# Forget gates' sums added by VectorE, and a chunk mask written instead of multiplied in

**Trace summary.** One profiled execution on the slowest core, in us unless ns is written; L12 is line 12 of the kernel. 1 busy time (PEld: TensorE's weight loads), 2 busy tenths in 40 slices (PEclk: granted clock), 3 DMA queues, 4 the chain that ended last, 5 costly groups with the idle time before them and its releaser, 6 DMA issues.

```text
span 1780.7 us, 22817 instructions
## 1 busy us (share of the span) xinstructions
PE 1624.3 (91%) x9782; PEld 1030.0 (58%) x9782; DVE 746.3 (42%) x1308; ACT 485.1 (27%) x820; POOL 155.2 (9%) x190
## 2 busy tenths in 40 slices
PE   7899999989999899998999888898989898988885
PEld 6899989989999888985333323232323232323221
DVE  5798765778885567653211111111212121212122
ACT  3445645446554435542100000000101010101001
POOL 1200001403550012010000000000000000000000
PEclk9999999999999899999999999999999999999998
DMA  8564434546665353646899999999999999999995
GB/s 187 166 205 146 131 119 123 173 132 190 190 190 181 122 177 107 230 171 238 356 424 423 422 425 423 424 423 423 424 424 424 424 423 425 424 423 425 424 424 243
DMA packets 210938, 526.45 MB, mean 296 GB/s; under 512 B 18745, under 2 KB 136414, under 8 KB 178062
## 3 DMA queue, kind: packets, MB, share of 16 engines
q1 hardware_dynamic: 207104, 519.34, 75.6%
q0 software_dynamic: 3184, 5.37, 1.6%
q10 hardware_dynamic: 542, 0.21, 0.0%
HBM read 523.24 MB, written 1.61 MB: 295 GB/s over the span
## 4 chain that ended last, share of the span: by engine, by line
PE 56%; DMA 36%; DVE 5%; ACT 2%; issue 1%; SPq 0%; POOL 0%; ACTq 0%; DVEq 0%
PE bank L594 55%; DMA slot_ring<-in_w_down 13%; DMA slot_memx<-in_w_down 8%; DMA slot_late<-in_w_down 5%; DMA slot_high<-in_w_down 4%; DMA slot_late<-in_w_gu 2%; DVE slot_ring_r L1856 1%; DMA slot_last<-in_w_gu 1%; DMA slot_high<-in_w_gu 1%; DMA slot_ring<-in_w_in 1%; PE bank L1105 1%; ACT high_r L1441 0%; DVE rstd L1895 0%; DVE rot_tmp L2256 0%; DVE x_sb L1864 0%
## 5 line engine op out<-in xcount | busy, mean ns | idle before, releaser
L594 PE MATMUL bank<-h_hi_r,high_r 128*128 128x256 f32 x1000 | 286.4, 286 | 3.6 <-DVE h_lo_r L1856 3.6
L1856 DVE TENSOR_TENSOR slot_ring_r<-slot_ring,high_r 128x1024 fp32r<-128x1024 f32 x198 | 244.9, 1279 | 97.4 <-ACT high_r L1441 95.0
L594 PE MATMUL bank<-h_lo_r,high_r 128*128 128x256 f32 x1000 | 284.3, 284 | 0.0
L594 PE MATMUL bank<-h_hi_r,slot_ring_r 128*128 128x256 f32 x952 | 270.4, 284 | 0.0
L1860 DVE TENSOR_SCALAR ga<-bank 128x512 f32<-128x512 f32 x32 | 22.1, 692 | 583.8 <-PE bank L594 583.8
L1441 ACT ACTIVATE high_r<-slot_ring 128x1024 fp32r<-128x1024 f32 x198 | 198.0, 1052 | 73.0 <-PE bank L594 47.0
L594 PEld LDWEIGHTS bank<-h_hi_r,high_r 128*128 128x128 f32 x1000 | 192.1, 192 | 5.6 <-DVE h_lo_r L1856 4.3
L594 PEld LDWEIGHTS bank<-h_lo_r,high_r 128*128 128x128 f32 x1000 | 192.4, 192 | 0.1
L1441 ACT ACTIVATE th_e<-ga 128x512 f32<-128x512 f32 x32 | 20.2, 630 | 619.7 <-DVE ga L1860 619.7
L594 PEld LDWEIGHTS bank<-h_hi_r,slot_ring_r 128*128 128x128 f32 x952 | 183.4, 193 | 0.0
L594 PE MATMUL bank<-slot_ring,xg 128*64 128x512 f32 x528 | 124.3, 603 | 12.1 <-DMA slot_ring<-in_w_gu 12.1
(11 more groups left out here) (413 smaller groups left out, 2925.9 us busy)
## 6 DMA issues: line engine op xcount, KB each, us to landing
slot_ring<-in_w_gu SPq DMA_DIRECT2D x66, 1024.0 KB, 22.1
slot_high<-in_w_gu SPq DMA_DIRECT2D x50, 1024.0 KB, 22.1
slot_ring<-in_w_down SPq DMA_DIRECT2D x49, 1024.0 KB, 22.7
slot_last<-in_w_gu SPq DMA_DIRECT2D x38, 1024.0 KB, 22.2
slot_ring<-in_w_in SPq DMA_DIRECT2D x36, 1024.0 KB, 5.0
slot_late<-in_w_gu SPq DMA_DIRECT2D x32, 1024.0 KB, 22.1
slot_high<-in_w_down SPq DMA_DIRECT2D x25, 1024.0 KB, 23.3
slot_ring<-in_w_up SPq DMA_DIRECT2D x44, 512.0 KB, 4.6
```

Of the source, the lines that this page charges most:

```text
L594: return e.matmul(o, lhs, rhs, start=start, stop=stop, skip_group_check=True)
L1856: return e.tensor_tensor(o, i, j, op)
```

**Timings so far.**

| what | before |
|---|---|
| time, median of 3 runs (lowest, highest) | 1783.1 us (1780.71, 1783.13) |
| profiled execution: time, span | 1782.5 us, 1780.7 us |
| mean granted TensorE clock over the span | 0.98 |
| busy over the span: TensorE, VectorE, ScalarE, GpSimd | 1624.3, 746.3, 485.1, 155.2 us |
| attention, 166 to 184 us: TensorE, VectorE busy, clock | 18.00, 13.39 us, 1.00 |
| attention, 202 to 220 us: TensorE, VectorE busy, clock | 18.00, 13.77 us, 1.00 |
| attention, 220 to 238 us: TensorE, VectorE busy, clock | 18.00, 12.68 us, 0.91 |
| differential scores, 662 to 679 us: TensorE, VectorE busy, clock | 17.00, 9.81 us, 1.00 |
| memory traffic in the experts' stage | about 424 GB/s |

**Reference program.**

```python
# forgetting attention, per head: F is the running sum of log(sigmoid(forget gate))
scores[q, k] = (q . k) * HEAD_DIM ** -0.5 + F[q] - F[k]     # for k <= q, else masked
# differential attention, per block of 128 queries
q_chunk = (q0 + jnp.arange(Q_BLOCK)) // CHUNK
k_chunk = jnp.arange(kend) // CHUNK
mask = k_chunk[None, :] <= q_chunk[:, None]
p = jax.nn.softmax(jnp.where(mask, s, -jnp.inf), axis=-1)
a = p[:, :, 0] - lam * p[:, :, 1]
```

**Modification.** The forget sums are no longer added by a product. TensorE transposes the sums once into columns (forget_cols, one column per head and block of queries), and VectorE moves them out of the bank. The negated sums go once to DRAM; for each head GpSimd loads them back as a row spread over 128 partitions (two buffers in turn) and adds the causal triangle to two of the row's three parts. VectorE's addition, which moved the scores out of the bank with the mask, becomes one with three operands: bank, column, row. In the differential attention the product of the identity and the mask is gone; VectorE writes -1e30 over the unseen part (64 partitions, two pieces of 64 columns) of each bank before it takes the maxima. The mask chunk1 leaves the constants; four small constants move ahead in their order, and two sets of buffers of two-row operands and their two memsets go.

```diff
@@ -717,6 +715,12 @@
             project(("qa", 1), hs, h_of("ln1_g"), (act, ("qa", 1)))
             forget_gate()
             ka_and_va()
+            banks.take(q, "forget columns")
+            q.wait_ge(*dve["forget rows"])
+            for t in range(TT):
+                m = e.transpose(bank("forget columns")[:, t * FOX_H:(t + 1) * FOX_H], zz[:, t * P:(t + 1) * P], ident[0:FOX_H, 0:FOX_H])
+            m.then_inc(*pe.step("forget columns"))
+            banks.give("forget columns", (dve, "forget columns"))
...
@@ -741,11 +745,8 @@
                     qt, kt = qc[r, pair, :], kc[r, pair, :]
                     q.wait_ge(*act["qc", 1])
                     q.wait_ge(*dve["kc", 1])
-                    q.wait_ge(*fox_in["fox"])
                 for c, qs, ks in ((PARTS[0], slice(128, 256), slice(0, 256)), (PARTS[1], slice(0, 128), slice(0, 128))):
-                    m = matmul(b[:, c], qt[:, qs], kt[:, ks], True, kind != "fox")
-                    if kind == "fox":
-                        m = matmul(b[:, c], fox_pair(fox_l, n)[:, qs], fox_pair(fox_rt, n)[:, ks], False, True)
+                    m = matmul(b[:, c], qt[:, qs], kt[:, ks], True, True)
                 m.then_inc(*pe.step(*name))
                 banks.give(name, (dve, ("biased", kind, n)))
 
@@ -900,10 +901,8 @@
                     banks.take(q, name)
                     q.wait_ge(*dve["rotated", "uq", head])
                     q.wait_ge(*dve["rotated", "uk", head])
-                    for c, qs, ks, cs in ((PARTS[0], slice(128, 256), slice(0, 256), slice(0, 256)),
-                                          (PARTS[1], slice(0, 128), slice(0, 128), slice(128, 256))):
-                        matmul(bank(name)[:, c], uq[r, head, qs], uk[r, head, ks], True, False)
-                        last = matmul(bank(name)[:, c], ident, C("chunk1")[:, cs], False, True)
+                    for c, qs, ks in ((PARTS[0], slice(128, 256), slice(0, 256)), (PARTS[1], slice(0, 128), slice(0, 128))):
+                        last = matmul(bank(name)[:, c], uq[r, head, qs], uk[r, head, ks], True, True)
                     last.then_inc(*pe.step(*name))
                     banks.give(name, (act, ("dexp", head, m)))
...
@@ -1315,10 +1314,23 @@
                 e.dma_start(diag_dram[i * SWA_H:(i + 1) * SWA_H, :, :],
                             diag_sb[i].rearrange("h (o m) -> h o m", o=1).broadcast_to([SWA_H, COPIES, TOEP])).then_inc(*diag_out.step("diag"))
             q.wait_ge(*dve["forget rows"])
-            for n in range(FOX_H):
-                e.dma_start(fox_pair(fox_l, n)[0:1, :], zz[n:n + 1, :]).then_inc(*fox_in.step("fox"))
-            for n in range(FOX_H):
-                e.dma_start(fox_pair(fox_rt, n)[1:2, :], ez[n:n + 1, :]).then_inc(*fox_in.step("fox"))
+            e.dma_start(fox_dram, ez).then_inc(*fox_out.step("fox"))
+
+            def fox_rows(n):
+
+                row = fox_row[n % 2]
+                if n >= 2:
+                    q.wait_ge(*dve["biased", FOX, n - 2])
+                q.wait_ge(*fox_out["fox"])
+                for c, w in ((0, S), (S, P)):
+                    e.dma_start(row[:, c:c + w], fox_dram[n:n + 1, 0:w].broadcast_to([P, w])).then_inc(*fox_ins[n % 2].step("fox", n))
+                q.wait_ge(*fox_ins[n % 2]["fox", n])
+                if n:
+                    q.wait_ge(*pool["fox", n - 1])
+                masked = row[:, P:3 * P].rearrange("p (c k) -> p c k", c=2)
+                e.tensor_tensor(masked, masked, C("causal")[:, P:2 * P].rearrange("p (c k) -> p c k", c=1).broadcast_to([P, 2, P]),
+                                ALU.add).then_inc(*pool.step("fox", n))
+
             q.wait_ge(*diag_out["diag"])
             q.wait_ge(*pe["x", 3])
             for n in range(16):
@@ -1329,6 +1341,13 @@
                 src = bass.AP(diag_dram.tensor, head * COPIES * TOEP + P - 1,
                               [[TOEP - 16, 8], [TOEP - 1, 16], [1, S]])
                 e.dma_start(toep[n % 8], src).then_inc(*toep_in[n % 8].step("toep", n))
+                if n == 7:
+                    fox_rows(0)
+                    fox_rows(1)
+                elif n >= 9 and n % 2:
+                    fox_rows(n // 2 - 2)
+            fox_rows(FOX_H - 2)
+            fox_rows(FOX_H - 1)
...
@@ -1984,8 +2003,6 @@
             ts(zz, bank("forget")[0:FOX_H, 0:S], bfg[:, 0:1], ALU.add).then_inc(*dve.step("forget"))
             own()
             stt(ez, zz, -1.0, zz, ALU.mult, ALU.max).then_inc(*dve.step("forget abs"))
-            e.memset(fox_l, 1.0).then_inc(*dve.step())
-            e.memset(fox_rt, 1.0).then_inc(*dve.step())
             q.wait_ge(*act["forget log"])
             stt(ez, zz, 0.0, ez, ALU.min, ALU.subtract).then_inc(*dve.step())
             own()
@@ -1996,6 +2013,7 @@
             ahead(("ka", 0))
             evac(("ka",), ka, bank(("ka", 0))[:, 0:S], ("ka", 0))
             conv_step(3)
+            evac(("forget columns",), forget_cols, bank("forget columns")[:, 0:TT * FOX_H], ("forget columns",))
             conv_step(4)
...
@@ -2011,14 +2029,20 @@
 
                 b, nm, sc = bank(("scores", kind, n)), stat_of(kind, n)[:, 0:2], score[kind]
                 i = 2 * n + (kind == "moba")
-                if kind != "fox":
+                if kind == "fox":
+                    q.wait_ge(*dve["forget columns"])
+                    q.wait_ge(*pool["fox", n])
+                else:
                     q.wait_ge(*toep_in[i % 8]["toep", i])
-                added = C("causal") if kind == "fox" else toep[i % 8]
                 q.wait_ge(*pe["scores", kind, n])
                 if n:
                     q.wait_ge(*pe["probs", kind, n - 1])
-                for c, cs in zip(PARTS, (slice(0, 256), slice(128, 256))):
-                    tt(sc[:, c], b[:, c], added[:, cs], ALU.add).then_inc(*dve.step("biased", kind, n))
+                for c, cs, t in zip(PARTS, (slice(0, 256), slice(128, 256)), (1, 0)):
+                    if kind == "fox":
+                        stt(sc[:, c], b[:, c], forget_cols[:, t * FOX_H + n:t * FOX_H + n + 1], fox_row[n % 2][:, c], ALU.add,
+                            ALU.add).then_inc(*dve.step("biased", kind, n))
+                    else:
+                        tt(sc[:, c], b[:, c], toep[i % 8][:, cs], ALU.add).then_inc(*dve.step("biased", kind, n))
                 own()
...
@@ -2221,6 +2245,10 @@
                 for m in range(2):
                     b, st = bank(("dscores", head, m)), stats[2 * head + m]
                     q.wait_ge(*pe["dscores", head, m])
+
+                    unseen = b[0:CHUNK, P:3 * P].rearrange("p (c k) -> p c k", c=2)[:, :, CHUNK:P]
+                    e.memset(unseen, NEG).then_inc(*dve.step())
+                    own()
```

More of the change, by code:

```diff
@@ L68, in shape_constants @@
     parts["ones"] = np.ones((P, P))
+    parts["iota2"] = np.tile(np.arange(CAP), (P, 2))
+    parts["part"] = i[:, None]
+    parts["slot"] = i[:, None] % CAP
+    parts["owners"] = np.concatenate([(i[:, None] // 64 == c) & (i[:, None] % NE == np.arange(NE)) for c in range(2)], axis=1)
     rot = np.zeros((P, P))
@@ L81, in shape_constants @@
     parts["freq"] = freq
[L82 to L85, removed]
     q, k = P + i[:, None], np.arange(S)[None, :]
     parts["causal"] = np.where(k <= q, 0.0, NEG)
-    parts["chunk1"] = np.where(k // CHUNK <= q // CHUNK, 0.0, NEG)
     inv = np.zeros((P, 4 * 16))
@@ L218, in hybrid_moe_program @@
             load_sem(n) for n in ("first", "x", "rest", "rows", "relb", "bfg", "sinks", "wfc", "lams", "wrt", "brt", "pos"))
-        diag_out, fox_in, mem_in, bias_landed, bdn_in, fg_in, out_stored = (
-            load_sem(n) for n in ("diag", "fox", "mem", "bias", "bdn", "fg", "out"))
+        diag_out, fox_out, mem_in, bias_landed, bdn_in, fg_in, out_stored = (
+            load_sem(n) for n in ("diag", "fox_out", "mem", "bias", "bdn", "fg", "out"))
+        fox_ins = [load_sem(f"fox{i}") for i in range(2)]
         x_ins = [x_in] + [load_sem(f"x{i}") for i in (1, 2, 3)]
@@ L234, in hybrid_moe_program @@
         n_const = const_cols["kept"][1]
-        CONST, COLS = 0, -(-n_const // 8) * 8
+        CONST, COLS = 0, -(-n_const // 8) * 8 + 64
         X = COLS + 4 * P
@@ L256, in hybrid_moe_program @@
         diag_dram = nc.dram_tensor("diag_dram", (BIAS_H, COPIES, TOEP), F32).ap()
+        fox_dram = nc.dram_tensor("fox_dram", (FOX_H, S), F32).ap()
         banks = Banks()
@@ L310, in hybrid_moe_program @@
         eps_col = {EPS1: small("eps1", 1), EPS2: small("eps2", 1)}
+        forget_cols = small("forget_cols", TT * FOX_H)
         FORGET = sm_at[0]
@@ L349, in hybrid_moe_program @@
         prob = {k: area(f"prob_{k}", 384) for k in KINDS}
-        fox_l, fox_rt = area("fox_l", 2 * S), area("fox_rt", 2 * S)
+        fox_row = [area(f"fox_row{i}", 384) for i in range(2)]
         diag_sb = [at(f"diag{i}", SCORE + i * TOEP, TOEP)[0:n, :] for i, n in enumerate((SWA_H, MOBA_H))]
@@ L357, in hybrid_moe_program @@
         conv_sq = glu[:, :, 0:S]
```

(7 more changed lines are left out.)

**After the run.** New time over old: 0.9969, so close to no change.

The changed kernel takes 1776.24 us (median of 20 runs, 1772.24 to 1781.16); the kernel before took 1782.41 us over 20 runs (1777.13 to 1784.2). The ratio is 0.9969, with a 95% interval of 0.9962 to 0.9976: 0.31% faster, 5.5 us by the ratio. The profiled execution took 1776.32 us, its span is 1774.5 us (1780.7 before).

The account below looks back on a forecast made before the run. TensorE was taken to set the pace where the change acts, busy without a gap in the attention stretch. The terms 8.3 - 0.3 + 2 + 1 = 11 us, taken as 10, gave 1773 us, range 1766 to 1780.

Parts of the forecast that it names:

- The mask's part: Differential attention: 8.3 us of TensorE products go, but VectorE's chain is 2.5 us behind and gets memsets; 1 us gained.
- The products' place in TensorE's queue: Attention stretch: removing the forget sums' two products frees 1.04 us of TensorE's queue per head, 8.3 us over eight heads.
- The clock: Attention stretches: clock falls after short products lose 6 us; without the two-row ones some may go, counted as 2 us.
- No new waits in the attention stage: Attention stretch: VectorE's longer addition doesn't end a TensorE wait, and no wait for GpSimd's row is expected.
- the wait for GpSimd's row: Forget heads: GpSimd makes its masked row a head or more ahead, so no wait expected; named as the strongest slowdown risk.
- buffers and weight splits: Whole kernel: some of the summed 11 us may be lost to these, so 10 us is taken.
- the addition: Forget heads: VectorE's addition stays with one more operand, perhaps 0.1 us more per head.
- The slower end that the forecast named: Forget heads: VectorE waits for GpSimd's row, 2 us a head beyond the saving, ending near 1791 us; slower had chance 0.05.
- The expert stage passes the gain on: Expert stage: bound by its weight loads, it should begin earlier by the gain, taken as 10 us, and pass it on.

Follow-up runs that it names:

- the forget part alone: The changed kernel with the chunk mask's products put back, so only the forget sums are changed; 1775.43 us, ratio 0.9964 to the kernel before.
- with this part alone: The kernel before with only the chunk mask changed, written by VectorE into the bank instead of multiplied in; 1783.73 us, ratio 1.0009 to the kernel before.

**Why the prediction was right or wrong.**

The kernel became 0.31% faster, 1776.2 us (1782.4 before) against a forecast of 1773 with a range of 1766 to 1780; the gain, 5.5 us by the ratio, is about half of the 10 that were forecast. The main cause is that the two-row products of the forget sums left the attention stage: that stage went from 148.6 to 138.4 us. With the forget part alone the kernel kept this gain (stage 138.3 us, time 0.9964 of before); with two-row products of zeros put back it lost all of it (stage 148.65 us, time 1.0020 of before). The mask's part gave nothing.

**The products' place in TensorE's queue: right mechanism, sized a little low.** The forecast was 1.04 us a head, 8.3 us in all. The forget scores and the next projection moved from 1.97 to 0.74 us apart: 1.23 us a head, 9.9 us. The forecast took the two products' own intervals; it missed that a score product also cost more while it stood between products of another row count. Of the 1.23 us, 0.65 are columns and the rest three changes of row count at about 0.2 us each, by the run with products of zeros over the scores' own 64 rows. The Trainium skill, "TensorEngine Tiling (Array Packing)", section Key Properties, says that a change of the tiling mode drains TensorE. The 0.2 us a change agree with that; that a drain is what takes them is not shown.

**The clock: right mechanism, sized low.** The forecast counted 2 us of the 6 that falls of the clock cost, since it was not sure that they would go. All went: the granted clock of the stage rose from 0.95 to 1.00. A head with a fall took 19.5 us in the kernel before, one like it without 18.0, and four of the eight, every second one, had a fall: 6 us. Products of zeros of the same columns over 2 and over 128 rows, put back into the changed kernel, gave 0.95 and 1.00, and stages of 148.65 and 142.12 us. So the falls go with the two-row products; why only every second head has one stays open. Such products are not the only cause of a fall: in the trace of the changed kernel with a longer VectorE program the clock fell once in this stage without them, 1.1 us after TensorE had waited 1.28 us for ScalarE. The Trainium skill, "TensorE: Matmul & The Clock Gate", Part 1, says that the clock follows how busy TensorE has been of late. In the stage whose clock fell four times TensorE shows as busy without a gap (148.64 of 148.64 us), so its busy column does not show the cause.

**No new waits in the attention stage: wrong.** The forecast said that VectorE's addition would not end a wait of TensorE, named the wait for GpSimd's row as the risk, and set 1 us aside for buffers and weight splits. The row was always there in time, and the addition grew by 0.12 us a head, as forecast. But TensorE, some 16 us quicker, caught up with VectorE and ScalarE in the second, third and fourth head, where the convolution's work stands too: it waited for normalised scores and for a bank under the gates' tanh, and was idle for 138.42 - 134.07 = 4.35 us; it had not been idle there before. So 9.9 + 6 became 10.2: the waits took back 4.35 us. Of the 1.3 us that are left of the difference, about 1 us may be waiting too, by an estimate: a product stands in the trace as 0.27 to 0.28 us long where the next starts 0.11 to 0.12 us after it, so each of the six waits shows about 0.16 us too short. That this part alone comes to the 10 us that the forecast gave for the whole is luck: two low terms against one left out. (The slower end that the forecast named, 2 us a head beyond what is saved, would be 1783 + 16 = 1799 us as it is worded; its 1791 goes with 2 us a head against the 8.3 saved.)

**The mask's part: the bound was right, the sign of what was left was wrong.** The forecast saw that VectorE's chain stood 2.5 us behind TensorE, took VectorE's earlier start against eight memsets of 0.3 us, and counted 1 us of gain instead of 8. Those terms held: VectorE started 1.2 us earlier after the first score, its chain of maximum, exponent, reciprocal and combination, map after map with ScalarE, took 25.67 us instead of 23.47, and the last difference was ready 26.7 us after the first score instead of 25.7. (The row that it read, at 688.52, has the transposes of the first difference; those of the last began at 689.51, 3.45 us behind VectorE.) TensorE did transpose the last difference 2.3 us earlier after the first score. The step that failed is that this would be passed on. TensorE's clock had fallen while it waited, and its next eight products took 3.42 us instead of 1.72. And the stage does not end on the transposes: ScalarE and VectorE go from the last map straight to splitting weights and then to the pool scaling, ScalarE began its last splits 0.4 us later after the first score, and the pool scaling came 0.4 us later. So the stage went from 33.7 to 34.1 us; with this part alone the kernel took 1.0009 of before (1.0000 to 1.0019).

TensorE's part shrank more than forecast, from 16.7 to 3.0 us. The mask's own products, 16 of them (32 records), held its queue for 0.63 + 0.42 us a map, 8.4 us, as forecast. The other 5.3 us came from the score products: with nothing between them, eight maps took 3.0 us, where 8 x 0.65 = 5.2 us is what their columns cost one after the other in the run with 64-row products of zeros. So the maps of the two halves of the rows overlap. The Trainium skill, "TensorEngine Tiling (Array Packing)", Key Properties, says that different tiles can run in parallel. The 3.0 us agree with it. None of this shortened the stage, which ScalarE and VectorE end.

**The expert stage passes the gain on: wrong at its end.** At the router the gain was still whole; at the end 1.9 us of it were gone. The router was reached 7.8 us earlier and the last expert's tanh 8.1 us earlier, but the end came only 6.2 us earlier in the profiled executions. VectorE jumps there over 215 instructions that aren't run. In the kernel before it then waited 1.4 us for TensorE; in the changed kernel and in five variants with a VectorE program 7 to 16 instructions longer it stood for 3.0 to 3.3 us with nothing to wait for. With 224 instructions more the 1.4 us were back. That speaks for the jump's target not being loaded; no record of a load shows it. The cost here is 1.6 to 1.9 us. The Trainium skill, "Runtime: NRT & Kernel Launch", section Instruction fetch mechanics, says that a taken branch to code outside the loaded blocks waits for a fetch. The place of the wait agrees.

By the stages the sum is -10.2 + 0.4 + 1.9 = -7.9 us, and 20 runs of each kernel give -5.5 (0.9976 to 0.9962 is -4.3 to -6.8). In the profiled execution the attention also began 1.8 us later than before, which makes -6.1 us of the 6.2 us by which its span is shorter. That start scatters from 147.4 to 150.8 us over the eight traces, with a mean of 149.2 in the six that have the forget part and 147.8 in the two that don't. Whether the change costs a microsecond there, for the transposes and what follows them, stays open.

**What to carry to other kernels.**

A product over few rows costs more than its columns: each change of row count holds TensorE's queue a little longer, and here the clock also fell, in every second head, under the full products behind such ones, which was worth 6 of some 16 us. Before counting TensorE time as gain, find the chain that ends the stage: where maps go one by one through VectorE and ScalarE, some 14 us less of TensorE gave nothing, and work moved to VectorE lengthened the stage. Ask what the engines of that chain do next, too: transposes that came 2.3 us earlier gave nothing, since VectorE and ScalarE were not waiting for them. Where the other engines only just keep up with TensorE, count the waits that begin when it is faster.

**What the runs showed of the hardware that was not expected.**

- Products over the two halves of the rows, with nothing of another row count between them, overlapped: 16 products of 256 and 128 columns took 3.0 us together, where a product of 256 columns among its own kind took 0.43 us and one of 128 took 0.22 (8 x 0.65 = 5.2 us one after the other).
- GpSimd's addition of 128x256, 0.77 us in the median, took 7.00 and 5.28 us for the first two rows, between 91 and 110 us; VectorE was busy for 26.00 of the 26.00 us from 84 to 110. That the two engines stood in each other's way was not tried. Both rows were used over 50 us later, so this cost nothing.
- A memset in a bank of 64x128 took 0.17 us, and the maximum began 0.20 us after its start (652.77 to 652.97), but it held VectorE's chain for 0.30 us. Without it the maxima began 0.08 us before the end of the combination ahead of them (669.31, where that ended at 669.39); with it they began 0.22 us behind that end (660.01 and 659.79).
